# Order of the split products and of VectorE's work at the start and at the joints of a float32 decoder block

### What does this kernel compute?

```python
def hybrid_layer(x, ...):
    h = rms_norm(x, norm_mix_pre)
    proj = h @ w_in
    u, v_sgu, q, k, v_att, gate_a, gate_b = jnp.split(proj, offs, axis=-1)
    a = chunked_spatial_gating(jax.nn.gelu(u), jax.nn.gelu(v_sgu), ln_v_gain, ln_v_bias, w_spatial, b_spatial)
...
    att = sliding_window_sink_attention(q, k, v_att, sinks)
    merged = jax.nn.sigmoid(gate_a) * (a @ w_a) + jax.nn.sigmoid(gate_b) * (att @ w_b)
    x = x + rms_norm(merged @ w_o, norm_mix_post)
    hf = rms_norm(x, norm_ff_pre)
    ff = jnp.square(jax.nn.relu(hf @ w_ff_in)) @ w_ff_out
    return x + rms_norm(ff, norm_ff_post)
```

### What does the change do?

At the start the products of the first two weight units with the four tiles of x are issued by part: high with high first, then high x with the low weight, then low x with the high weight, each with its own wait; for the second unit and the first two tiles the low weight comes last, behind the transposes of the third tile. ScalarE squares the third tile ahead of the rounding of the second weight unit, and VectorE norms it ahead of the subtraction for that unit. In the chunks, VectorE takes P2's first bank into its sum ahead of the next subtraction (second and third chunk only), and in the last chunk the weight sum T3b is moved behind the merges of P1. The low parts of four of the seven left operands move from `op_lo` to a new tensor, `op_lo_sums`, and the gain `g_ff_post` moves to the other region of SBUF.

```diff
             hi_of(0)
             turn_hi(0, 0, actB_hi)
             turn_hi(0, 1, actB_hi)
+            square(2)
             hi_of(1)
-            square(2)
             square(3)
...
             turn_lo(0, 1, actB_hi, actB_lo)
+            norm(2)
             lo_of(1, 1)
-            norm(2)
             norm(3)
...
-            op_hi, g_ff_post = group(a, [("op_hi", [P, PAIRS, 7, 2 * P], F32R), ("g_ff_post", [P, D], F32)])
-        ctx.enter_context(nc.sbuf_tensor("region_a", [P, 2 * KT * S], F32))
+            op_hi, op_lo_sums = group(a, [("op_hi", [P, PAIRS, 7, 2 * P], F32R),
+                                          ("op_lo_sums", [P, PAIRS, 4, 2 * P], F32R)])
+        ctx.enter_context(nc.sbuf_tensor("region_a", [P, PAIRS * 11 * 2 * P], F32))
...
                     for made in {8: ["T2b"], 10: ["T4a"]}.get(at, []):
                         weight_sum(c, made)
-                    lo_ahead(item(c, at))
-                    for made in {8: ["T3b"], 10: ["T4b"]}.get(at, []):
-                        weight_sum(c, made)
+                    if name != "P2" or c == 0 or last:
+                        lo_ahead(item(c, at))
+                    if at == 10:
+                        weight_sum(c, "T4b")
+                    if at == 8 and not last:
+                        weight_sum(c, "T3b")
                     if 0 < c and not last and name in ROTATING:
                         dst = {"P1": sum1, "P6": sum6, "P4": sum4, "P2": sum2}[name]
                         for p in range(2):
                             bank_done(name, p)
                             nc.vector.tensor_tensor(dst[:, p], acc[:, p], dst[:, p], ALU.add).then_inc(taken, 1)
+                            if name == "P2" and p == 0:
+                                lo_ahead(item(c, at))
                     if last and name == "P1":
                         merged_so_far()
                         for p in range(2):
                             bank_done(name, p)
                             merge(sum2[:, p], acc[:, p], sum2[:, p])
                             merge(sum6[:, p], acc[:, p], sum6[:, p], signal=taken)
+                        weight_sum(c, "T3b")
...
             turn_tile(0, x0, 0)
             turn_tile(0, x0, 1)
-            for n, t in ((0, 0), (0, 1), (1, 0), (1, 1), (0, 2), (1, 2), (0, 3), (1, 3)):
+
+            def both_high(n, t):
+                pe.wait_ge(hi_made, n + 1)
+                pe.wait_ge(turned_hi, t + 1)
+                for q in range(2):
+                    nc.tensor.matmul(acc[:, t], actB_hi[:, 2 * n + q, t * P:(t + 1) * P], moving(w_hi, n)[:, q],
+                                     start=n == 0 and q == 0, stop=False)
+
+            def weight_low(n, t):
+                pe.wait_ge(lo_made, n + 1)
+                for q in range(2):
+                    m = nc.tensor.matmul(acc[:, t], actB_hi[:, 2 * n + q, t * P:(t + 1) * P], moving(w_lo, n)[:, q],
+                                         start=False, stop=False)
+                return m
+
+            def x_low(n, t):
                 pe.wait_ge(turned_lo, t + 1)
-                pe.wait_ge(lo_made, n + 1)
-                m = rows_step(n, actB, 2 * n, t, n == 0, False)
-                if t == TT - 1:
-                    m.then_inc(pe_done, 1)
-                if n == 1 and t < 2:
-                    turn_tile(0, x0, t + 2)
+                for q in range(2):
+                    m = nc.tensor.matmul(acc[:, t], actB_lo[:, 2 * n + q, t * P:(t + 1) * P], moving(w_hi, n)[:, q],
+                                         start=False, stop=False)
+                return m
+
+            for t in range(2):
+                both_high(0, t)
+                weight_low(0, t)
+                x_low(0, t)
+            for t in range(2):
+                both_high(1, t)
+                x_low(1, t)
+            turn_tile(0, x0, 2)
+            weight_low(1, 0)
+            weight_low(1, 1)
+            turn_tile(0, x0, 3)
+            for t in (2, 3):
+                for n in range(2):
+                    both_high(n, t)
+                    weight_low(n, t)
+                    m = x_low(n, t)
+                    if t == TT - 1:
+                        m.then_inc(pe_done, 1)
```

More of the change, by code:

```diff
@@ L353, in hybrid_block @@
                     ("junk_wo", [P, D], F32), ("g_mix_post", [P, D], F32), ("g_ff_pre", [P, D], F32)])
-            sum1, sum6, sum4, sum2, s_raw, ff_act, op_lo, down_raw = group(a, [
+            sum1, sum6, sum4, sum2, s_raw, ff_act, op_lo, g_ff_post, down_raw = group(a, [
                 ("sum1", [P, 2, COL], F32), ("sum6", [P, 2, COL], F32), ("sum4", [P, 2, COL], F32),
                 ("sum2", [P, 2, COL], F32), ("s_raw", [P, 4, 2 * P], F32), ("ff_act", [P, 4, S], F32),
-                ("op_lo", [P, PAIRS, 7, 2 * P], F32R), ("down_raw", [P, PAIRS, 2, D], F32)])
+                ("op_lo", [P, PAIRS, 3, 2 * P], F32R), ("g_ff_post", [P, D], F32), ("down_raw", [P, PAIRS, 2, D], F32)])
         with ExitStack() as a:
-            _, mix = group(a, [("pad3", [P, 22528], F32), ("mix", [P, TT, D], F32)])
-        ctx.enter_context(nc.sbuf_tensor("region_b", [P, 26624], F32))
+            _, mix = group(a, [("pad3", [P, 19456], F32), ("mix", [P, TT, D], F32)])
+        ctx.enter_context(nc.sbuf_tensor("region_b", [P, 23552], F32))
         acc = ctx.enter_context(nc.psum_tensor("acc", [P, 4, COL], F32))
@@ L1315, in _ @@
                         dve.wait_ge(s_made, count + 4)
-                        nc.vector.tensor_tensor(op_lo[:, j, 3:7].rearrange("p a s -> p (a s)"),
+                        nc.vector.tensor_tensor(op_lo_sums[:, j].rearrange("p a s -> p (a s)"),
                                                 s_raw[:].rearrange("p a s -> p (a s)"),
@@ L1667, in item_product @@
                     j = 2 * h + jj
-                    at = (slice(None), j, LEFT[name], slice(p * P, (p + 1) * P))
+                    left, tokens = LEFT[name], slice(p * P, (p + 1) * P)
+                    a_lo = op_lo[:, j, left, tokens] if left < 3 else op_lo_sums[:, j, left - 3, tokens]
                     hi, lo = moving(w_hi, r % SLOTS)[:, jj], moving(w_lo, r % SLOTS)[:, jj]
-                    m = product(BANKS[name][:, p], (op_hi[at], op_lo[at]), (hi, lo),
+                    m = product(BANKS[name][:, p], (op_hi[:, j, left, tokens], a_lo), (hi, lo),
                                 j == 0 and (not resident or c == 0),
```

### What did one profiled run look like?

The page is one execution under the profiler, slowest core; times in us unless marked ns, Lnnn a source line. Parts: engine busy times, 40 slices in busy tenths (PEclk is TensorE's granted clock), DMA queues, the critical chain, the costliest instruction groups (busy, mean ns, idle before and its releaser), DMA issues.

```text
span 780.2 us, 9927 instructions
## 1 busy us (share of the span) xinstructions
PE 766.6 (98%) x3640; PEld 641.7 (82%) x3640; DVE 527.1 (68%) x881; ACT 365.1 (47%) x609; POOL 62.7 (8%) x115
## 2 busy tenths in 40 slices
PE   7999999999999999999999999999999999999995
PEld 6888888888888888888888998888888788878874
DVE  5723667787776336885635769845895579758897
ACT  4522656665656734232325545544443344334533
POOL 2000000122323003000001200000000000000004
PEclk9999999999999999999999999999999999999998
DMA  8333232221222631426331453136003720162005
GB/s 296 103 115 107 60 103 68 68 81 56 83 79 82 189 106 57 119 71 243 108 108 55 162 183 115 51 128 227 27 1 89 255 88 1 55 219 105 0 1 108
DMA packets 92156, 81.34 MB, mean 104 GB/s; under 512 B 2896, under 2 KB 77648, under 8 KB 92112
## 3 DMA queue, kind: packets, MB, share of 16 engines
q1 hardware_dynamic: 90864, 79.70, 31.7%
q0 software_dynamic: 576, 1.05, 1.0%
q10 hardware_dynamic: 672, 0.01, 0.0%
HBM read 77.60 MB, written 3.15 MB: 103 GB/s over the span
## 4 chain that ended last, share of the span: by engine, by line
PE 96%; DVE 1%; DMA 1%; ACT 0%; DVEq 0%; issue 0%; POOL 0%; SPq 0%; ACTq 0%; POOLq 0%
PE acc L1414 28%; PE acc L1416 28%; PE acc L1415 28%; PE aux L1415 2%; PE aux L1416 2%; PE aux L1414 2%; PE aux L1527 1%; PE aux L1526 1%; DMA g_pre<-in_norm_mix_pre 1%; PE aux L1536 1%; PE aux L1601 1%; PE acc L1555 1%; PE acc L1552 1%; PE aux L1509 1%; PE aux L1456 1%; DVE x L974 0%
## 5 line engine op out<-in xcount | busy, mean ns | idle before, releaser
L1414 PE MATMUL acc<-actB_hi,w_hi 128*128 128x512 f32 (+1 forms) x544 | 207.2, 381 | 0.8 <-DVE sum L1357 0.8
L1416 PE MATMUL acc<-actB_hi,w_lo 128*128 128x512 f32 (+1 forms) x544 | 205.3, 377 | 0.0
L1415 PE MATMUL acc<-actB_lo,w_hi 128*128 128x512 f32 (+1 forms) x544 | 205.0, 377 | 0.0
L955 DVE TENSOR_TENSOR w_lo<-w_raw,w_hi 128x1024 fp32r<-128x1024 f32 x72 | 87.7, 1223 | 83.2 <-ACT w_hi L673 82.6
L1414 PEld LDWEIGHTS acc<-actB_hi,w_hi 128*128 128x128 f32 x544 | 102.4, 188 | 19.7 <-DVE w_lo L1233 1.6
L1416 PEld LDWEIGHTS acc<-actB_hi,w_lo 128*128 128x128 f32 x544 | 102.4, 188 | 19.0
L1415 PEld LDWEIGHTS acc<-actB_lo,w_hi 128*128 128x128 f32 x544 | 102.5, 188 | 18.1
L673 ACT ACTIVATE w_hi<-w_raw 128x1024 fp32r<-128x1024 f32 x72 | 75.5, 1052 | 71.1 <-PE acc L1416 68.8
L1414 PE MATMUL acc<-w_hi,actB_hi 128*128 128x512 f32 x160 | 62.7, 392 | 1.4 <-DVE actB_lo L965 1.3
L1416 PE MATMUL acc<-w_hi,op_lo 128*128 128x512 f32 x160 | 63.5, 397 | 0.0
L1415 PE MATMUL acc<-w_lo,op_hi 128*128 128x512 f32 x160 | 63.4, 396 | 0.0
(11 more groups left out here) (192 smaller groups left out, 1296.9 us busy)
## 6 DMA issues: line engine op xcount, KB each, us to landing
w_raw<-in_w_in SPq DMA_DIRECT2D x44, 512.0 KB, 3.8
w_raw<-in_w_ff_in SPq DMA_DIRECT2D x32, 512.0 KB, 4.1
down_raw<-in_w_ff_out SPq DMA_DIRECT2D x16, 1024.0 KB, 6.7
w_raw<-in_w_b SPq DMA_DIRECT2D x8, 512.0 KB, 3.6
w_raw<-in_w_a SPq DMA_DIRECT2D x8, 512.0 KB, 3.7
w_raw<-in_w_o SPq DMA_DIRECT2D x8, 512.0 KB, 3.9
x<-in_x SPq DMA_DIRECT2D x4, 512.0 KB, 7.7
x<-in_x SPq DMA_DIRECT2D x1, 2048.0 KB, 8.6
```

The costliest lines, as they stand in the source:

```text
L955: nc.vector.tensor_tensor(w_lo[:, j], w_raw[:, j], w_hi[:, j].bitcast(F32), ALU.subtract).then_inc(lo_made, 1)
L1414: nc.tensor.matmul(o, a_hi, b_hi, start=first, stop=False)
L1415: nc.tensor.matmul(o, a_hi, b_lo, start=False, stop=False)
L1416: return nc.tensor.matmul(o, a_lo, b_hi, start=False, stop=last)
```

### How fast was the old version?

| | |
|---|---|
| time, median of 3 runs | 781.8 us (780.94 to 783.09) |
| time of the profiled execution | 781.92 us |
| its span | 780.2 us |
| TensorE (PE) busy | 766.6 us, 98% |
| VectorE (DVE) busy | 527.1 us, 68% |
| ScalarE (ACT) busy | 365.1 us, 47% |
| TensorE's share of the chain that ended last | 96% |
| TensorE busy from 0 to 20 us | 15.55 us |
| TensorE busy from 20 to 100 us | 79.88 us |
| TensorE idle ended by VectorE's sum (line 1357) | 0.8 us in 2 waits |
| VectorE's subtraction for one weight unit (line 955) | 1223 ns |

### Did it help?

Run time stayed within half a per cent, down by 0.45%.

| | before | after |
|---|---|---|
| time, median | 781.78 us (780.94 to 783.09, 5 runs) | 777.99 us (777.76 to 778.41, 5 runs) |
| ratio, with its 95% interval | | 0.9955 [0.9943, 0.9967] |
| span of the profiled execution | 780.2 us | 776.2 us |
| TensorE busy | 766.6 us | 764.3 us |

The number of matmuls is the same, 3640, and TensorE's busy time still fell by 2.3 us. A closed gap shortens the span more than the busy time, so I looked for matmuls that had become faster.

The account below looks back on a forecast made before the run. The prediction took TensorE, busy for 98% of the span, to bound the kernel. Start 1.0 us plus joints 1.1 us, last chunk zero, made 2.1 us (0.27%): 779.7 us, range 778.7 to 781.0.

Parts of the forecast that it names:

- No matmul is added or removed, so only its gaps can pay.: Whole kernel: TensorE, busy 98% of the span, keeps its matmuls, so only closed gaps gain time; 2.1 us in sum.
- The start: First weight products: high-high by part run earlier, fourth tile's norm ends 19.6 to 20.0, tile 2's low-part wait gone; 1.0 us.
- The slower case: Last chunk's moved sum and subtraction too late, second weight stalls TensorE at start, each some 2 us; about 784.5; chance 0.05.
- The joints: Between chunks: VectorE's sum ahead of the weight's subtraction takes 0.55 us off the wait at two joints; 1.1 us.
- The last chunk: Start at 743.90, 0.28 us late, is freed, but VectorE works without pause to the last weight's low part; counted zero.

### Why was the prediction right about the gaps and wrong about the time?

The kernel went from 781.8 to 778.0 us; the forecast was 779.7, with 778.7 as its lower bound. The gain has three parts of about the same size: the start (1.0 us), the waits between two chunks (1.3 us) and faster matmuls (1.3 us). The third is the one that the forecast did not have and the main cause of its miss. It comes from the move of four low operands to the new tensor `op_lo_sums`: their rows now start at the same offset within 512 bytes as those of their high partners, and each product of 24 matmuls that uses them takes 5.44 us instead of 5.55. With the old places put back and the new order kept, the kernel took 779.1 us, and its three first chunks 1.28 us more.

- **"No matmul is added or removed, so only its gaps can pay."** This is the step that failed. The matmuls themselves became faster: TensorE's busy time fell by 2.3 us at an equal count, and 1.7 us of that came back with the old places. The diff moved operands of 16 of the 28 products (P1 to P7 in each of four chunks), and I gave the move no term because it looked like bookkeeping. The trace of the kernel before could not price it, but it could have raised the question: the matmuls of these products stood 0.231 us apart, while matmuls of the same shapes in the products just ahead of them stood 0.2267 apart, 43.52 us for 192 without a wait.
- **Which property of the place.** P4 has its low operand in `op_lo`, P7 in `op_lo_sums`. With `op_lo` moved up by 128 bytes, to the offset of the others, P4 fell from 5.54 to 5.44 us; with `op_lo_sums` moved to a multiple of 512, P7 rose from 5.44 to 5.55; with all tensors moved by 384 bytes together, P7 stayed at 5.44 and P4 at 5.54. So neither the region nor a start at a multiple of 512 makes a product slow, but a low operand whose offset within 512 bytes differs from that of the operands used with it. Only one difference was tried, the low operand 128 bytes behind the high one, at two positions and at the same cost. A distance between the two tensors that is an odd multiple of 512 (215 times, `op_lo` moved by 128 bytes) was as fast as an even one (56 times, `op_lo_sums`), so what counts repeats every 512 bytes or every 256; which of the two stays open. Two of the three matmuls of a product are the longer ones, 396 and 397 ns against 389: the one that reads the low operand and the one ahead of it, during which it is loaded. That points to a change of offset between one stationary operand and the next, since the weights that stream beside them have the offset of the high operand; it is argued from these durations, and no run separated the stationary from the streaming operand. The loads' own records do not account for it: only the load of the high operand behind the low one is longer, 192 against 188 ns.
- **The start, forecast 1.0 us.** Right in size and path. From the first norm to the third tile's product the time fell from 12.70 to 11.78 us, and 0.09 us more up to the first chunk. VectorE's norm of the fourth tile set its end: it ended at 19.68, inside the 19.6 to 20.0 that was forecast. That it fell inside is partly luck: the third tile's norm came 1.4 us earlier (15.52 against 16.94; 0.24 of it by a gain vector that arrived earlier), not 1 us, and a slow operation of GpSimd then held the fourth by up to 0.45 us. With the old start the kernel took 1.0 us more, 778.97 us. The slower case feared that TensorE would stall on the second weight; it does not, as that weight's low products run right behind the third tile's transposes.
- **The joints, forecast 1.1 us.** Right, and slightly small. At the seam of two chunks TensorE waited until VectorE had added a bank to its sum; with that sum taken ahead of a weight's subtraction, the matmuls there went from 0.78 to 0.24 us apart, at two seams. With the old order the kernel took 779.0 us. The worth in the trace is 1.3 us: besides the two gaps, 0.14 and 0.10 us came back in the matmuls behind them. The first matmul after the wait was followed by the next in 0.31 us instead of 0.23, and those of the next 2.4 us stood up to 0.24 apart; why was not tested.
- **The last chunk, forecast zero.** Right, and it held for the faster matmuls too. The weight sum was moved so that P6 could start on time: it did, 0.23 us behind the matmul before it instead of 0.51. But VectorE has no pause of over 0.1 us from 737.9 to 765.4 us in the kernel before and from 734.1 to 761.6 in the changed one, 27.5 us in both, and TensorE's last products wait for what it makes there. The faster products and the freed start of P6 save TensorE time that it then waits, so from the chunk's first matmul to the last half product (12 matmuls) but one it takes 77.33 us with the old places, 77.33 with the new ones, and 77.34 with every product fast. The other half of the slower case, that the moved sum would come too late, is not there either. No run put this sum back alone.
- **The sum.** Start 1.0, joints 1.3 and places 1.3 make 3.6 us of the 4.0 between the profiled executions. Of the rest, 0.24 is an earlier first norm, whose start varied from 8.53 to 9.05 us among the executions looked at, and 0.15 lies behind the last half product but one, a stretch that varied from 13.1 to 14.2 us. The medians of the timed runs say less than the traces here: each of the three parts undone alone cost 1.0 to 1.1 us, 3.1 us together, and the other 0.7 of the 3.8 us was not measured by a run.

TensorE's issue, in the Trainium skill's page "TensorE: Matmul & The Clock Gate" (section Back-to-back issue gap), is set by the weight load and the matmul together, which fits a load that costs more when its operand starts at another offset than the last one. Its sustained figure there for 512 columns is about 131 ns, and the 227 ns measured here with float32r operands is far above it; the measurement decides. The page "SBUF — State Buffer" (section Specifications (TRN2)) says that SBUF has lines of 16 bytes and that each crossing to a new line pays a penalty. By that rule no difference would appear here, as all these operands start at multiples of 128 bytes; the measured 5.44 against 5.55 us is another effect.

### What carries over to other kernels?

A diff that moves a tensor belongs in the sum of a kernel bound by TensorE: compare the spacing of matmuls of one form in stretches without a wait before taking it for fixed. Where stationary operands of float32 matmuls alternate, high and low part, allot them so that their rows start at the same offset within 512 bytes; a pad of 128 bytes took 1.8% off such a product. And a gain on the bounding engine is worth nothing in a stage where another engine has a chain as long: the last chunk stayed at 77.3 to 77.4 us whatever TensorE gained in it.

### What did the hardware show that I had not expected?

The offset effect itself: 0.11 us for 24 matmuls, some 4 ns each, whatever region the operand lies in.

GpSimd's small power operation, 0.57 us at 14.92 us of the changed kernel, took 1.40 us at 16.97, while VectorE ran a subtraction of two SBUF operands from 16.73 to 17.95. Of the 20 such operations in that trace, the six that began while VectorE ran an instruction with two SBUF inputs took 0.96 to 1.58 us, the other 14 took 0.55 to 0.57. The Trainium skill's page "SBUF — State Buffer" (section Who interferes with whom) says that a VectorE instruction with two SBUF inputs contends with a GpSimd instruction that reads SBUF; the trace agrees, and the fourth tile's norm started at 18.40, where VectorE itself was free at 17.95: up to 0.45 us of the start lie here. The kernel before had the like: a GpSimd operation that took 0.23 us at 6.07 took 1.25 us at 17.05, beside the third tile's norm.

The profiled executions differ in TensorE's clock at the start. Stretches of the run with `op_lo_sums` moved (columns: stretch, length, busy with count, granted clock, DMA share, GB/s):

```profile
12.00:14.00 2.00, 2.00 (x8) 0.50 1.02 402
14.00:16.00 2.00, 2.00 (x8) 0.70 1.05 396
```

and of the changed kernel:

```profile
12.00:14.00 2.00, 1.96 (x10) 1.00 1.03 406
14.00:16.00 2.00, 2.00 (x10) 1.00 1.05 397
```

A granted clock of 0.50 is the 1.2 GHz level. From the first norm to the third tile's product that execution took 12.25 us instead of 11.78. The execution with the old order at the joints was like it, with a granted clock of 0.50 from 12 to 14 us and 12.36 us to the third tile's product; all the others had 1.00 there. So a start that is compared by span has to be looked at for its clock first.
